# Attention normalisation multiplies moved from VectorE to GpSimd in a two-layer hybrid encoder

## The diff under test

The two multiplies of `yafin` (branch A) and of `ybfin` (branch B) are taken out of the VectorE program and put into the GpSimd program, at the same place of the plan. In `yafin` the order in which the elements are walked is turned round: the source is read in runs and the result written with a stride of 16 elements, where before it was the other way. GpSimd waits for the completion of its own earlier clears before them, and its later clears wait for the multiplies. On VectorE `sumb` gets a wait for the multiply that last read its `ob` buffer.

```diff
+        ob_gate = [None] * 8
...
+            ob_gate[:] = [("ya", total["ya"])] * 8
...
+                ob_gate[oi[0][0]] = ob_gate[oi[1][0]] = d["y"]
...
-                        put("sumb", g=g, i=i, u=u, sk=sk_tok)
+                        put("sumb", g=g, i=i, u=u, sk=sk_tok, y=ob_gate[i])
...
-                elif kind == "yafin":
-                    d, c = it["d"], it["c"]
-                    sl = slice(it["Q"] * 512, (it["Q"] + 1) * 512)
-                    e.wait_ge(*at(d["e"]))
-                    for u, rows in ((0, U0), (1, U1)):
-                        op = e.tensor_tensor(out=yaT[rows, c, sl].rearrange("p (s r) -> p s r", r=16),
-                                             in0=acc[u][rows, sl].rearrange("p (r s) -> p s r", r=16),
-                                             in1=Dn[d["di"]][rows, :].rearrange("p (r s) -> p s r", r=16), op=ALU.mult)
-                    op.then_inc(sem["ya"], 1)
...
+                    if new(it["y"]):
+                        e.wait_ge(*at(it["y"]))
                     e.wait_ge(*at(g["sums"]))
...
         def pool(e):
             new = once()
             done = [0]
+            marked = collections.Counter()
...
+                elif kind == "yafin":
+                    d, c = it["d"], it["c"]
+                    sl = slice(it["Q"] * 512, (it["Q"] + 1) * 512)
+                    if new(("clr", done[0])):
+                        e.wait_ge(sem["clr"], done[0])
+                    e.wait_ge(*at(d["e"]))
+                    for u, rows in ((0, U0), (1, U1)):
+                        op = e.tensor_tensor(out=yaT[rows, c, sl].rearrange("p (s r) -> p r s", r=16),
+                                             in0=acc[u][rows, sl].rearrange("p (r s) -> p r s", r=16),
+                                             in1=Dn[d["di"]][rows, :].rearrange("p (r s) -> p r s", r=16), op=ALU.mult)
+                    op.then_inc(sem["ya"], 1)
+                    marked["ya"] += 1
+                elif kind == "ybfin":
+                    d, b = it["d"], it["b"]
+                    if new(("clr", done[0])):
+                        e.wait_ge(sem["clr"], done[0])
+                    e.wait_ge(*at(d["e"]))
+                    for u, rows in ((0, U0), (1, U1)):
+                        op = e.tensor_tensor(out=qb_blk(rows, b), in0=ob[it["oi"][u]][rows, :].rearrange("p (c t) -> p c t", c=4),
+                                             in1=Dn[d["di"]][rows, :].rearrange("p (c t) -> p c t", c=4), op=ALU.mult)
+                    op.then_inc(sem["yb"], 1)
+                    marked["yb"] += 1
...
                 elif kind == "clrx":
+                    for name in ("ya", "yb"):
+                        if marked[name]:
+                            e.wait_ge(sem[name], marked[name])
```

More of the change, by code:

```diff
@@ L1472, in vector @@
                                     in1=sk, op=ALU.add).then_inc(sem[g["bank"]["free"][0]], 1)
[L1473 to L1479, removed]
                 elif kind == "mga":
```

## The computation

```python
def dilated_mixer(q, k, v, biases):          # branch A: windows (128,1), (512,4), (2048,16)
    for (w, d), bias in zip(DILATED_PATTERNS, biases):
        half = w // (2 * d)
        ...
        o, lse = banded_attention(to_sub(q), to_sub(k), to_sub(v), bias, half, half)
        ...
    wts = jax.nn.softmax(jnp.stack(lses, axis=0), axis=0)
    return jnp.einsum('pbsh,pbshd->bshd', wts.astype(q.dtype), jnp.stack(outs, axis=0))

for l in range(DEPTH):
    h = rmsnorm(x, norm_mix_g[l])
    proj = jnp.einsum('bsd,de->bse', h, w_in[l])
    qa, ka, va, qb, kb, vb, ga, gb = jnp.split(proj, split_points, axis=-1)
    ...
    ya = dilated_mixer(qa, ka, va, biases_a)
    yb, _ = banded_attention(qb, kb, vb, bias_b, WINDOW_B, WINDOW_B, sink=sink_b[l])
    merged = (jax.nn.sigmoid(ga) * jnp.einsum('bsc,cd->bsd', ya, w_branch_a[l])
              + jax.nn.sigmoid(gb) * jnp.einsum('bsc,cd->bsd', yb, w_branch_b[l]))
    x = x + jnp.einsum('bsd,de->bse', merged, w_out[l])
    ...                                      # SwiGLU, per-layer embedding
```

## Baseline

| | us |
|---|---|
| median of three runs | 2287.98 |
| the profiled execution's own time | 2288.25 |
| its span (slowest core) | 2286.7 |
| TensorE matmul busy | 2099.0 (92%) |
| VectorE busy | 1175.2 (51%) |
| ScalarE busy | 946.8 (41%) |
| GpSimd busy | 186.7 (8%) |

### Profiler output for the unedited kernel

One profiled execution on the slowest core, in us unless ns is written; L12 is line 12 of the kernel. 1 busy time (PEld: TensorE's weight loads), 2 busy tenths in 40 slices (PEclk: granted clock), 3 DMA queues, 4 the chain that ended last, 5 costly groups with the idle time before them and its releaser, 6 DMA issues.

```text
span 2286.7 us, 34182 instructions; the slowest of 8 cores (2281.0 to 2286.7 us)
## 1 busy us (share of the span) xinstructions
PE 2099.0 (92%) x11296; PEld 1028.3 (45%) x11296; DVE 1175.2 (51%) x1931; ACT 946.8 (41%) x1527; POOL 186.7 (8%) x201
## 2 busy tenths in 40 slices
PE   5887878899999999999988887798999999999998
PEld 1555533344444444444446555243444444444443
DVE  3788876565421221125856887765555112211276
ACT  4677886544321001113656778844443110011132
POOL 4110000010100000000130100000001000000000
PEclk8999999999999999999999999999999999999999
DMA  8641432455735303531253413413746532052113
GB/s 228 106 61 27 57 93 34 60 71 98 109 37 79 37 1 39 78 37 28 97 102 74 52 29 49 111 20 56 129 56 93 75 41 37 1 76 41 21 34 139
DMA packets 233795, 149.27 MB, mean 65 GB/s; under 512 B 87515, under 2 KB 211579, under 8 KB 233595
## 3 DMA queue, kind: packets, MB, share of 16 engines
q0 software_dynamic: 152240, 85.01, 29.5%
q1 hardware_dynamic: 81388, 62.08, 9.3%
HBM read 211.07 MB, written 21.00 MB: 101 GB/s over the span
## 4 chain that ended last, share of the span: by engine, by line
PE 79%; ACT 8%; issue 6%; DVE 5%; DMA 1%; ACTq 0%; DVEq 0%; SPq 0%
PE ps L1219 27%; PE ps L1124 14%; PE ps L1232 13%; PE ps L1194 5%; PE ps L1205 4%; PE ps L1244 4%; PE ps L1183 3%; PE ps L1165 3%; ACT YP L1320 2%; PE ps L1135 2%; ACT G L1327 2%; PE ps L1114 1%; DVE YP L1453 1%; PE ps L1253 1%; PE ps L1145 1%
## 5 line engine op out<-in xcount | busy, mean ns | idle before, releaser
L1219 PE MATMUL ps<-hT,ring 128*128 128x512 bf16 x2816 | 608.8, 379 | 0.0
L1124 PE MATMUL ps<-hT,ring 128*128 128x512 bf16 x1856 | 490.3, 389 | 26.2 <-ACT scr L1338 13.2
L1219 PEld LDWEIGHTS ps<-hT,ring 128*128 128x128 bf16 x2816 | 275.3, 98 | 332.5
L1320 ACT ACTIVATE YP<-ps 128x512 bf16<-128x512 f32 x504 | 290.7, 591 | 187.8 <-PE ps L1165 182.5
L1346 ACT ACTIVATE scr<-ps 128x512 f32<-128x512 f32 x176 | 95.5, 595 | 629.9 <-PE ps L1219 629.8
L1509 DVE TENSOR_TENSOR G<-ps,scr 128x512 bf16<-128x512 f32 x176 | 113.3, 686 | 465.6 <-PE ps L1219 465.6
L1232 PE MATMUL ps<-G,YP 128*128 128x512 bf16 x1408 | 305.2, 379 | 0.0
L1124 PEld LDWEIGHTS ps<-hT,ring 128*128 128x128 bf16 x1856 | 179.7, 100 | 198.7 <-issue 44.5
L1183 PE MATMUL ps<-YP,G 128*128 128x128 bf16 (+2 forms) x1272 | 201.8, 260 | 66.2 <-DVE X L1439 27.6
L1430 DVE TENSOR_TENSOR YP<-YP,Ebuf 128x512 bf16<-128x512 bf16 x504 | 202.6, 421 | 103.6 <-ACT YP L1320 100.3
L1232 PEld LDWEIGHTS ps<-G,YP 128*128 128x128 bf16 x1408 | 137.6, 98 | 166.3
(11 more groups left out here) (89 smaller groups left out, 1853.1 us busy)
## 6 DMA issues: line engine op xcount, KB each, us to landing
ring<-w_in POOLq DMA_DIRECT2D x42, 512.0 KB, 9.3
X<-x SPq DMA_DIRECT2D x16, 1024.0 KB, 18.6
YP<-w_ffn_down POOLq DMA_DIRECT2D x8, 1408.0 KB, 18.5
ring<-w_ffn_gate POOLq DMA_DIRECT2D x20, 512.0 KB, 8.5
ring<-w_ffn_up POOLq DMA_DIRECT2D x20, 512.0 KB, 10.2
ring<-w_out POOLq DMA_DIRECT2D x8, 1024.0 KB, 10.7
xscr<-X SPq DMA_DIRECT2D x8, 1024.0 KB, 4.2
X<-xscr SPq DMA_DIRECT2D x8, 1024.0 KB, 14.5
```

The costliest lines, as they stand in the source:

```text
L1124: mm = e.matmul(psb[bank["b"]][:, :], lhsT=it["lhsT"], rhs=it["rhs"], start=(k == 0), stop=(k == 7))
L1219: mm = e.matmul(psb[bank["b"]][:, :], lhsT=it["W"][:, wi, k, it["mi"] * 128:(it["mi"] + 1) * 128], rhs=hc(k, n), start=(k == 0), stop=(k = ...
L1320: e.activation(out=P[st["ps"]], in_=psb[bank["b"]][:, :], func=AF.Exp).then_inc(sem[bank["free"][0]], 1)
```

## Forecast, written ahead of the run

The step's round trip through TensorE, VectorE and ScalarE was taken as the bound, with VectorE's queue fullest. Sum: 2288 - 25 (relief) + 28 (stall) + 2 (handover, clock) = 2293 us, range 2262 to 2322.

## Timing with the edit

Run time went up by 1.8%.

| after | us |
|---|---|
| median (the kernel before beside it: 2288.28) | 2330.48 |
| the profiled execution's own time | 2329.13 |
| its span (slowest core) | 2327.6 |
| VectorE busy | 1125.6 |
| GpSimd busy | 423.0 |

The ratio is 1.0185 (95% interval 1.0165 to 1.0205): 42 us slower, outside the predicted range of 2262 to 2322 us; whether it is more than 2% the interval leaves open. One of the four executions of the kernel before was in the chip's slow state (2550.42 us), so over its fast ones the median is 2287.98 us, and every other time, median and ratio here is of fast executions alone. After, the page's core is core 5; before, core 0.

What follows compares the result with a forecast made beforehand.

Steps and rivals of the forecast that it cites:

- what the relief is worth: Attention stretch: branch A's multiplies leave VectorE; a third of their 74 us counted as gained, about 25 us over both layers.
- Branch B's 44 us of VectorE time: Branch B's multiplies, 43.8 us leaving VectorE: held to matter less, because branch B's second half is filled with merge matmuls.
- The 2 us for handing over and a lower clock: Handing over between the engines and a lower clock after the stalls: may add 2 us.
- 28 us of stall: First and third pair boundaries: multiplies behind GpSimd's weight loads make the next first sum some 10 and 4 us late.
- the length of GpSimd's multiply: Each multiply on GpSimd, reading two float32 sources: estimated at 1.0 to 1.5 us, no worse than VectorE's 1.16 us.
- its sentence on the other side: GpSimd multiplies of 2.5 us or more lengthen all six boundaries and both batches per layer: about 2340 us; over 2% slower 0.07.

## Review

### Why the prediction was wrong

The change made the kernel 42 us slower (2288.3 to 2330.5 us), where 2293 us was predicted with a range of 2262 to 2322. The main cause: at the end of each of branch A's first three head pairs, in both layers, the next pair's first sum overwrites what the multiplies read, so it waits for the last of them, and on GpSimd that one comes late, because weight loads stand ahead of it in GpSimd's queue and because each multiply takes 2.43 us instead of VectorE's 1.16. VectorE stands idle 73.7 us at these six boundaries. With the loads issued behind them the kernel took 2301.9 us; with the multiplies of the last quarter, the one that a boundary waits for, also cut to a sixteenth and the rest left out, 2275.4 us, below the kernel before.

By differences of these runs' medians the 42 us are made of

| step | kernel | us | difference |
|---|---|---|---|
| | before | 2288.3 | |
| branch A's multiplies leave VectorE, and take GpSimd almost no time | all quarters cut to a sixteenth, loads behind the boundary | 2256.6 | -31.7 |
| three quarters of them at full length | last quarter cut, loads behind the boundary | 2275.4 | +18.8 |
| the last quarter at full length | all in full, loads behind the boundary | 2301.9 | +26.5 |
| the loads ahead of the last two quarters | after | 2330.5 | +28.6 |

Taken execution by execution the last three steps lie between 17.7 and 21.6, 24.4 and 28.5, and 26.2 and 30.7 us. The first one holds the later loads too, which were not run by themselves in the kernel before. Branch B's net part is nothing: with its multiplies alone on GpSimd the kernel took 2286.5 us, a ratio of 0.9993 (0.9980 to 1.0005).

**Right in size: what the relief is worth.** A third of branch A's 74 us, about 25 us, was counted as gained, because ScalarE would take over as the fullest queue. The run with short multiplies shows 32 us, some 10 of it because a boundary then costs 2.0 us instead of 3.6, so that some 22 are left for the 25. The third itself had no working, and no run shows that it was ScalarE that took over: the agreement is partly luck. Branch B's 44 us of VectorE time were held to matter less; net of what its multiplies hold up, moving them brought nothing. The 2 us for handing over and a lower clock no run prices by itself; the mean granted clock of the same 282 us went from 0.95 to 0.93 on the core shown after.

**Right: the loads in GpSimd's queue stall the next pair.** 28 us of stall were forecast at the four of the six boundaries that have loads ahead of them. Issuing the loads later took 28.6 us away. That the two agree is partly luck: in the forecast these 28 us held 5 us for four multiplies, which took 9.5, while the loads let go of GpSimd at 149.4 us on the same core, not at 155.2 as in the kernel before.

**Wrong: the length of GpSimd's multiply.** It was estimated at 1.0 to 1.5 us, "no worse than the 1.16 us of before", from a clear of the same shape that took 518 ns. Branch B's multiply was in that range, 1.29 us; branch A's, which writes bf16 with a stride of 16 elements, took 2.43 us. So a quarter takes 4.9 us, and each of the six boundaries waits longer even where no load is in the way (6.2 us against some 3.6). Against a multiply of almost no time that is 26.5 us, against VectorE's 3.6 us still some 16 (six times 2.6), as an estimate, and the sum had nothing for it. With the source strided instead of the result a multiply took 1.96 us and the kernel still 2330.2 us. The Trainium skill, "GPSIMD Engine Reference", section 3.1, gives GpSimd about 2.6 cycles per element for two sources, at 1.2 GHz; for 512 elements that is an estimate of 1.1 us, which fits branch B's 1.29 us. The Trainium skill, "GPSIMD Engine Reference", section 7, adds half for reads whose step is over 8 bytes, and the trace agrees: 1.96 us, read at a step of 128 bytes, is 1.5 times 1.29.

**Wrong: that GpSimd's work beside VectorE is free.** The sum left it out. The bias multiplies of the steps, which VectorE does from two SBUF sources, went from 421 to 553 ns in the mean (66 us in total) with an unchanged median of 420 ns: those that meet a GpSimd multiply wait until it is done, up to 2.1 us, and the instructions with a source in PSUM keep their time. With every multiply left on VectorE and 64 further ones of the same shape on GpSimd, on buffers of their own and with nobody waiting, the bias multiplies took 550 ns and the kernel 2345.0 us (1.0182 to 1.0365 of the kernel before). With the loads out of the way the first three quarters' multiplies, for which nothing waits soon, cost 18.8 us, and TensorE's wait for the bias multiplies shows most of it: 31.1 us instead of 17.0. The prediction had named slowing in its sentence on the other side, multiplies of 2.5 us or more and 2340 us, and both figures came close; but it had the slowing the wrong way round, GpSimd slowed by VectorE. GpSimd's four multiplies during a stall of VectorE took 2.39 us each, against 2.43 in the mean, so they are long by themselves, and it is VectorE that is held up. The Trainium skill, "SBUF — State Buffer", section "Who interferes with whom", says that a VectorE instruction with two SBUF inputs contends with a GpSimd instruction that reads SBUF, and calls what they share an exclusive lock; the trace agrees, with 2145 ns for a 420 ns multiply beside GpSimd's of 2426 ns.

So the prediction had the gain and the queue, which cancel within 3 us; what was missing are the two prices of a long instruction on GpSimd, 26.5 and 18.8 us, and the 42 us are about their sum.

### What to carry to other kernels

Before work is moved to GpSimd, look for the place where the next phase waits for its last piece, and count there what stands ahead in its queue and the full length of the instruction: off that path multiplies of 1.3 us cost nothing net (branch B), on it those of 2.4 us cost 26 us at six places. A load that GpSimd issues, and that is needed much later, belongs behind such a piece. Time freed on VectorE is only worth what its instructions with two SBUF sources don't lose to the same work on GpSimd.

### What the runs showed of the hardware

- A GpSimd multiply of 64x512 float32 to bf16 took 1.29 us in runs of 128 elements, 1.96 us with sources read at a step of 32 elements (128 bytes) and 2.43 us with the result written at a step of 16 (32 bytes); VectorE took 0.68 us for the first and 1.16 us for the second. GpSimd's 2.43 us were 2.39 us while VectorE stood idle.
- A VectorE multiply with two SBUF sources that meets it lasts until GpSimd's is done (up to 2145 ns instead of 420), whether or not the buffers have anything in common; those with one source in PSUM kept their 0.69 and 1.08 us beside it.
- Eight weight loads issued in a row from GpSimd, at the first boundary, held its queue for 14.7 to 19.9 us in the kernel before, the changed one and the one with the loads behind the boundary: 0.9 us each and the rest in gaps of 3.5 to 6.7 us after each three.
